# Conditioning panels of an adaLN hybrid layer: how they ride between the weight granules of a two-layer step

## What was changed

The conditioning panels ride in other places. In the mixing stage of layer 0, 24 panels ride on 240 granules (the input projection and most of the output projection), one in ten granules, in two halves of two units, after granules 2 and 7 of the ten. In layer 1 there are 16, one in fourteen granules, halves after granules 2 and 9. In the FFN a panel rides whole, four units in one piece, after the second granule of every sixteen: 32 panels in layer 0, over all three parts, up and down (two in the last down phase), and 8 in part 0 of layer 1. Two more slots, RAWB, hold units in the FFN. The turn comes after the following panel's first granule in the mixing stage and after the seventh granule in the FFN. It is now two ordinary float32 matmuls with ROWS as weights and nine columns STRIPS (a matrix that adds the four strips' shares), and DVE only adds the bias. After each norm the first two panels take pairs together: SHARED lists their sixteen granules, and the weights are laid out in that order; two granules are split in the norm after each pair from the third on. The six convolutions of the LRU branch move to later granules. SP waits, ahead of the FFN's loads, for the GLA states to be written (RAWB lies where they were).

```diff
-ADA_MIX, ADA_PART0, ADA_PART1 = 96, 32, 64
-ADA_AT = (2, 3, 5, 6)
+RIDE, RIDING, RIDE_FIRST = (5, 7), (24, 16), (16, 72)
+FFN_RIDING, FFN_FIRST = (32, 8), (40, 88)
+SHARED = [(panel, k) for k in range(6) for panel in range(2)] + [(panel, k) for panel in range(2) for k in (6, 7)]
...
+        RAWB = at("RAWB", [P, 2, 4, 256], f32, m_at + 66304)
+        ADA_SUM, ADA_T, ADA_T2 = PS[:, 7, 0:256], PS[:, 7, 256:288], PS[:, 6, 0:32]
...
+            def ada(slot, a, i=0, step=0, after=None):
+                if after is not None:
+                    sp.wait_ge(ada_used, i * step + after)
+                tile = (RAWA if slot < 2 else RAWB)[:, slot % 2]
+                sp.dma_start(tile, unit_of(w_ada, i * step + a)).then_inc(ada_loaded[slot], 16)
...
+                def panels(n, i=0):
+                    step, u = 4 * RIDE[l], m + 4
+                    for j in range(4):
+                        for k in range(RIDE[l]):
+                            main(u, i, step)
+                            u += 1
+                            if k in (0, RIDE[l] // 2 + (1 - l)):
+                                for v in range(2):
+                                    unit = n + 4 * j + v + (2 if k else 0)
+                                    new = l == 0 and isinstance(i, int) and unit < a + 2
+                                    ada(v, unit, i, 16, None if new else unit if unit == a else unit - 1)
...
+                sp.wait_ge(state_out, l * 128 + 128)
+                sp.wait_ge(mix_ready, l * 8 + 8)
+                sp.wait_ge(ada_used, 4 * FFN_FIRST[l])
+                with sp.Fori(0, FFN_RIDING[l]) as i:
+                    for u in range(8):
+                        main(m + 127 + u, i, 8)
+                        if u < 4:
+                            ada(u, a + u, i, 4, a + u - 3)
...
@@ ScalarE: norm, and one iteration of the up-projection
-                    if 3 <= i < 7:
-                        his(l, 0, first + i - 3, 1)
+                    if i >= 2 and n:
+                        if i == 4:
+                            ada_rows(FFN_FIRST[l])
+                        his(l, 0, G_FFN + 2 * i, 2)
+                    elif i >= 2:
+                        upto(l, 2 * i + 2 - LOOK)
...
+                    def up_panels(i):
+                        if riding:
+                            ada_rows(n_up, i)
+                        his(l, i * 2, G_UP[p] + LOOK + 4, 4)
+                        act.wait_ge(split_used, i * 16 + used(l, G_UP[p] + 8))
+                        evacuate_up(i, 0)
+                        his(l, i * 2, G_UP[p] + LOOK + 8, 8)
+                        silu(i)
+                        act.wait_ge(split_used, i * 16 + used(l, G_UP[p] + 16))
+                        evacuate_up(i, 1)
+                        his(l, i * 2, G_UP[p] + LOOK + 16, 4)
+                        hidden_hi(i)
...
@@ VectorE: the sum, the norm
-                V.tensor_reduce(mod, turned.rearrange("p (b c s) -> p b s c", b=2, c=4)[:, :, 0:9, :], AX.X, ALU.add).then_inc(adt_free, 1)
-                drain()
-                V.tensor_tensor(mod, mod, bias.unsqueeze(2).broadcast_to([P, 2, 9]), ALU.add)
+                V.tensor_tensor(MOD[:, bass.ds(i * 2 + 2 * panel, 2), :], turned.rearrange("p (b s) -> p b s", b=2)[:, :, 0:9],
+                                bias.unsqueeze(2).broadcast_to([P, 2, 9]), ALU.add).then_inc(adt_free, 1)
...
-                    if 2 <= i < 6:
-                        los(l, 0, first + i - 2, 1)
+                    if i >= 2 and n:
+                        los(l, 0, G_FFN + 2 * i, 2)
+                        if i == 5:
+                            ada_sum(ADA_T2, FFN_FIRST[l])
+                    elif i >= 2:
+                        upto(l, 2 * i + 2 - LOOK)
...
-                    upto(l, 9 + 8 * (j // 2) + 2 * (j % 2))
+                    upto(l, (15, 17, 18, 20, 25, 27)[j])
...
@@ TensorE
-                    op = nc.tensor.transpose(turned[:, 128 * b:128 * b + 128], ROWS[:, 128 * b:128 * b + 128], IDENT)
+                    op = mm(turned[:, 16 * b:16 * b + 9], ROWS[:, 128 * b:128 * b + 128], STRIPS, True, True)
...
+            def ada_pair(l, k):
+                n = RIDE_FIRST[l] + k // 2
+                if k % 2 == 0:
+                    pe.wait_ge(adt_free, n)
+                for v in range(2):
+                    pe.wait_ge(ada_loaded[v], 16 * ((0, 80)[l] + k + 1))
+                    strips(RAWA, v, 2 * (k % 2) + v)
+            def ada_panel(l, n, i=0):
+                k = n - FFN_FIRST[l]
+                for u in range(4):
+                    pe.wait_ge(ada_loaded[u], i * 16 + 16 * (k + 1 + ((48, 112) if u < 2 else (0, 32))[l]))
+                    strips(RAWA if u < 2 else RAWB, u % 2, u)
...
-                    if g % 8 == 0 and 0 < g <= G_OA:
-                        ada_turn(ADA_T, ADA_ALONE + a // 4 + g // 8 - 1)
-                    if g % 8 in ADA_AT and g < G_OA:
-                        u = ADA_AT.index(g % 8)
-                        ada_unit(a + g // 8 * 4 + u, u, free=None if u else ADA_ALONE + a // 4 + g // 8)
+                    if 0 < g <= 2 * RIDE[l] * RIDING[l] and g % (2 * RIDE[l]) == 0:
+                        ada_turn(ADA_T, RIDE_FIRST[l] + g // (2 * RIDE[l]) - 1)
+                    if g < 2 * RIDE[l] * RIDING[l] and g % RIDE[l] == 2:
+                        ada_pair(l, g // RIDE[l])
...
+                    def up_panels(i, order):
+                        for g, (side, k) in enumerate(order):
+                            if k == 0:
+                                pe.wait_ge(pair_free[side], i + pair_value(l, Q_UP[p]))
+                            if p == 0:
+                                pe.wait_ge(hn_ready, l * 32 + (16 + 2 * k + 2))
+                            granule(l, i * 2, G_UP[p] + g, side, (2 * k, 2 * k + 1), HH, HL, k == 0, k == 7, FULL)
+                            if riding and g == 1:
+                                ada_panel(l, n_up, i)
+                            if riding and g == 6:
+                                ada_turn(ADA_T2, n_up, i)
...
+                                    if riding and l + 1 < DEPTH and (j, g) == (0, 1):
+                                        ada_panel(l, n_up + n, i)
+                                    if riding and l + 1 < DEPTH and (j, g) == (0, 6):
+                                        ada_turn(ADA_T2, n_up + n, i)
```

More of the change, by code:

```diff
@@ L144, in build @@
         WLO = new("WLO", [P, 4, 2, 256], f32r)
-        CST = new("CST", [P, 305], f32)
+        CST = new("CST", [P, 314], f32)
         PAR = new("PAR", [P, DEPTH, N_PAR], f32)
@@ L231, in build @@
         raw_loaded = [sem(f"raw_loaded{i}") for i in range(4)]
-        ada_loaded = [sem(f"ada_loaded{i}") for i in range(2)]
+        ada_loaded = [sem(f"ada_loaded{i}") for i in range(4)]
         ada_used = sem("ada_used")
@@ L432, in _ @@
-                for u in range(2):
-                    main(rest + u)
-                rest += 2
-                with sp.Fori(0, (m + UNITS - rest) // 4) as i:
-                    for u in range(4):
-                        main(rest + u, i)
+                def panels(n, i=0):
[9 more added lines that the diff above has]
+                                    ada(v, unit, i, 16, None if new else unit if unit == a else unit - 1)
@@ new lines, in _ @@
+                if l == 0:
+                    panels(a)
+                    with sp.Fori(1, RIDING[l] // 4) as i:
+                        panels(a, i)
+                else:
+                    with sp.Fori(0, RIDING[l] // 4) as i:
+                        panels(a, i)
+                for u in range(4 + RIDING[l] * RIDE[l], 127):
+                    main(m + u)
+                sp.wait_ge(state_out, l * 128 + 128)
+                sp.wait_ge(mix_ready, l * 8 + 8)
+                sp.wait_ge(ada_used, 4 * FFN_FIRST[l])
@@ new lines, in _ @@
+                a = 4 * FFN_FIRST[l]
+                with sp.Fori(0, FFN_RIDING[l]) as i:
[3 more added lines that the diff above has]
+                            ada(u, a + u, i, 4, a + u - 3)
+                rest = 127 + 8 * FFN_RIDING[l]
+                for u in range(rest, rest + (UNITS - rest) % 4):
+                    main(m + u)
+                rest += (UNITS - rest) % 4
+                if rest < UNITS:
+                    with sp.Fori(0, (UNITS - rest) // 4) as i:
+                        for u in range(4):
+                            main(m + rest + u, i)
@@ L781, in _ @@
+                    if p == 0:
+                        up_shared()
+                    with act.Fori(1 if p == 0 else 0, n) as i:
+                        up_panels(i)
                     if k == 4:
-                        with act.Fori(0, 8) as i:
-                            his(l, i, G_DOWN[p] + LOOK + 4)
+                        with act.Fori(0, 4) as i:
+                            if riding and l + 1 < DEPTH:
+                                ada_rows(n_up + n, i)
+                            his(l, i * 2, G_DOWN[p] + LOOK + 4, 16)
```

(8 more changed lines are left out.)

289 lines of the change are left out of this document (126 added, 163 removed).

## What the kernel has to compute

```python
for l in range(DEPTH):
    mod = silu(c) @ w_ada[l] + b_ada[l]                  # 2048 -> 6 * 2048, for each of 9 sequences
    sh1, sc1, g1, sh2, sc2, g2 = split(mod, 6)
    hn = rmsnorm(x, norm1_g[l]) * (1 + sc1) + sh1
    z = hn @ w_in[l]                                     # GLA, RG-LRU and retention heads, side by side
    x = x + g1 * (concat(gla(z), rglru(z), retention(z)) @ w_out[l])
    hn = rmsnorm(x, norm2_g[l]) * (1 + sc2) + sh2
    u = causal_conv3(hn @ w_up[l])                       # 2048 -> 2 * 5632
    x = x + g2 * ((silu(u[gate]) * u[val]) @ w_down[l])
y = rmsnorm(x, final_g)
```

## Where the time went without the edit

| | |
|---|---|
| median of the runs shown (3) | 3660.3 us (3660.27 to 3662.57) |
| the profiled execution | 3662.12 us |
| its span, first to last instruction | 3660.3 us |
| mean granted TensorE clock | 0.964 |
| data moved | 646.99 MB, 177 GB/s over the span |

### Its profile

One profiled execution on the slowest core, in us unless ns is written; L12 is line 12 of the kernel. 1 busy time (PEld: TensorE's weight loads), 2 busy tenths in 40 slices (PEclk: granted clock), 3 DMA queues, 4 the chain that ended last, 5 costly groups with the idle time before them and its releaser, 6 DMA issues.

```text
span 3660.3 us, 66060 instructions
## 1 busy us (share of the span) xinstructions
PE 3449.8 (94%) x23748; PEld 3098.7 (85%) x23748; DVE 1979.0 (54%) x3987; ACT 1492.7 (41%) x2516; POOL 36.3 (1%) x72
## 2 busy tenths in 40 slices
PE   5799999998999999999998899999989999999997
PEld 2468888887999978899996788878979999999997
DVE  0444354556665455556655443555666656664665
ACT  1343344434554333334444433444454434443443
POOL 1000000000000000000000000000000000000000
PEclk9699999988999999999998999999999999999999
DMA  8646555534554566544454566553445544444443
GB/s 297 241 176 228 205 203 170 170 116 137 202 198 157 189 221 228 205 146 148 152 173 149 197 211 207 183 185 123 151 150 198 194 145 149 149 149 150 149 155 113
DMA packets 175528, 646.99 MB, mean 177 GB/s; under 512 B 19792, under 2 KB 19920, under 8 KB 175120
## 3 DMA queue, kind: packets, MB, share of 16 engines
q1 hardware_dynamic: 168192, 612.44, 48.6%
q0 software_dynamic: 7184, 32.43, 2.6%
HBM read 630.31 MB, written 14.49 MB: 176 GB/s over the span
## 4 chain that ended last, share of the span: by engine, by line
PE 83%; DMA 5%; DVE 4%; ACT 3%; DVEq 2%; issue 1%; ACTq 1%; SPq 0%; POOL 0%; POOLq 0%
PE PS L1235 81%; DMA RAWA<-in_w_ada 3%; DMA RAW<-in_w_ada 2%; PE PS L1239 2%; DVE WLO L813 1%; DVEq L803 1%; ACT WHI L532 1%; PE PS L1277 0%; ACTq L519 0%; DVE ST L1151 0%; ACTq L523 0%; DMA KD<-in_k_kd 0%; ACT NT L631 0%; DVEq L806 0%; PE PS L1336 0%
## 5 line engine op out<-in xcount | busy, mean ns | idle before, releaser
L813 DVE TENSOR_TENSOR WLO<-RAW,WHI 128x512 fp32r<-128x512 f32 x1568 | 1059.6, 690 | 1243.6 <-ACT WHI L532 1214.9
L532 ACT ACTIVATE WHI<-RAW 128x512 fp32r<-128x512 f32 x1568 | 984.4, 631 | 1695.1 <-PE PS L1235 1684.9
L1235 PE MATMUL PS<-HH,WHI 128*128 128x320 f32 (+2 forms) x4864 | 1573.3, 323 | 62.3 <-DVE HL L883 49.4
L1235 PE MATMUL PS<-HH,WLO 128*128 128x320 f32 (+2 forms) x4864 | 1523.0, 313 | 0.0
L1235 PE MATMUL PS<-HL,WHI 128*128 128x320 f32 (+2 forms) x4864 | 1522.8, 313 | 0.0
L1235 PEld LDWEIGHTS PS<-HH,WHI 128*128 128x128 f32 (+2 forms) x4864 | 924.4, 190 | 196.5 <-issue 162.5
L1235 PEld LDWEIGHTS PS<-HL,WHI 128*128 128x128 f32 (+2 forms) x4864 | 927.0, 191 | 0.0
L1235 PEld LDWEIGHTS PS<-HH,WLO 128*128 128x128 f32 (+2 forms) x4864 | 926.0, 190 | 0.0
L1235 PE MATMUL PS<-MH,WHI 128*128 128x320 f32 x1408 | 436.0, 310 | 6.6 <-DVE ML L1206 4.8
L1235 PE MATMUL PS<-ML,WHI 128*128 128x320 f32 x1408 | 435.4, 309 | 0.0
L1235 PE MATMUL PS<-MH,WLO 128*128 128x320 f32 x1408 | 435.4, 309 | 0.0
(11 more groups left out here) (234 smaller groups left out, 1845.3 us busy)
## 6 DMA issues: line engine op xcount, KB each, us to landing
RAW<-in_w_main SPq DMA_DIRECT2D x784, 512.0 KB, 3.3
RAWA<-in_w_ada SPq DMA_DIRECT2D x320, 512.0 KB, 4.1
RAW<-in_w_ada SPq DMA_DIRECT2D x64, 512.0 KB, 5.0
out_gla<-ST POOLq DMA_DIRECT2D x8, 648.0 KB, 4.1
out_ret<-RST POOLq DMA_DIRECT2D x8, 576.0 KB, 4.7
ST<-in_st_gla POOLq DMA_DIRECT2D x8, 576.0 KB, 5.9
RST<-in_st_ret POOLq DMA_DIRECT2D x8, 512.0 KB, 7.2
X<-in_x POOLq DMA_DIRECT2D x4, 640.0 KB, 9.0
```

The costliest lines, as they stand in the source:

```text
L532: A(WHI[:, g % 4], RAW[:, s, half:half + 2, :], ACT.Copy).then_inc(hi_ready, 1)
L813: V.tensor_tensor(WLO[:, g % 4], RAW[:, s, half:half + 2, :], WHI[:, g % 4].bitcast(f32), ALU.subtract).then_inc(split_ready, 1)
L1235: return nc.tensor.matmul(out, w, x, start=start, stop=stop)
```

## A guess before measuring

TensorE, busy 94% of the span, was taken as the bound. The terms 57.8 - 19.7 + 19.0 + 27.4 + 11 + 0 - 8 summed to 87.5 us off 3660.3, giving 3573, range 3550 to 3600.

## Measured

Change in run time: -2.5%.

The kernel before took 3660.3 us (3660.0 to 3662.6, 4 runs) and the changed one 3568.2 us (3566.8 to 3571.2, 4 runs): a ratio of 0.975, with an interval of 0.973 to 0.977. The profiled execution of the changed kernel took 3568.93 us, its span is 3567.1. The forecast was 3573.

What follows compares the result with a forecast made beforehand.

Steps and rivals of the forecast that it cites:

- pieces: Conditioning strips outside the norm stretches: halves at 1.19 and whole panels at 2.05 replace single units; saves 57.8 us.
- turn: Panel turn as ordinary float32 matmuls: 0.47 us against 0.21, at 76 turns outside the norms; 19.7 us lost.
- two turns in an iteration: Part 1 of layer 0: second turn's wait for VectorE, 2.37 us in each of eight iterations, goes; 19.0 us gained.
- norms, pairs shared: Stretches after the four norms: 43.0 us in mixing and 44.2 in the FFN with shared pairs; 27.4 us gained.
- loads: TensorE's waits for conditioning units in mixing: layer 1 gets back 11 us, layer 0 gains 0.
- retaken by waits on VectorE: GLA levels in mixing: a sixth of the lost strip time, 8 us, comes back as KP waits.
- The stated range: Whole kernel: 3550 to 3600 us, from the terms' bounds added with half their width each way.
- The rival that the strips drain after each unit: Conditioning strips: pieces are no cheaper than single units; 3631 us, chance 0.06.
- The stall in part 1: Layer 0's FFN iterations with two panels: TensorE idle before the second turn; eight times 2.37, 19.0 us gained.
- slower rival: Layer 0's mixing: each of 24 second pieces waits on loads, 3.7 us or more; worst 3789 us, chance 0.03.
- the rival by which VectorE and ScalarE take the freed time: Mixing stages: two thirds of the strip gain, 30 us instead of 8, lost to waits; 3595 us, chance 0.13.

Runs made afterwards that it cites:

- the second run of the changed kernel: The changed kernel, unedited, run again beside the repeated transposes version: 3569.4 us, ratio 0.9762 to the kernel before.
- the experiment with the first sum earlier: Kernel before, with VectorE taking the first sum of a part 1 iteration in layer 0 after four low splits, not eight: 3643.2 us, ratio 0.9949.
- with transposes: Changed kernel with the turn made by two transposes again and VectorE summing the four shares: 3551.0 us, and 3553.4 when run again.
- the kernel with single FFN units: Changed kernel with 36 of the 40 FFN panels in four single units again, turn after granule 10: 3591.3 us, ratio 0.9831.
- with early loads: Changed kernel with the second half's two loads in layer 0's mixing issued one main unit earlier: 3551.6 us, ratio 0.9711.
- with both: Changed kernel with both the turn by transposes and the earlier loads in layer 0's mixing: 3541.9 us, ratio 0.9687.
- with quarter loads: Changed kernel with mixing-stage conditioning loads, except layer 0's first four panels, bringing a quarter unit; later modulation not computed: 3555.2 us, ratio 0.9712.
- unshared: Changed kernel without shared pairs after the norms, splits and LRU convolutions back in plain order: 3592.7 us, ratio 0.9815.

## Looking back

### Why the prediction was right

Each term of the sum against what measured it:

| term | forecast | measured |
|---|---|---|
| pieces | 57.8 | 30.66 and 31.65 an iteration: 0.99 a panel; 1.19 a half; 57.8 stands |
| turn | -19.7 | -0.20 to -0.23 each; if all 76 pay it: -15 to -17.5 |
| two turns in an iteration | 19.0 | 18.8, and about 3 of dips |
| norms, pairs shared | 27.4 | 21.6 |
| loads | 11 | 3.2 in layer 0, 8.5 in layer 1 |
| retaken by waits on VectorE | -8 | KP +0.2 and -1.7, MOD +4.1 |

The last two rows are waits as the traces count them (layer 0: 11.1 to 7.9, layer 1: 11.2 to 2.7; KP from 10.8 to 11.0 and to 9.0, the first from the earlier trace rows, and 10.7 in layer 1 before; MOD in layer 1 from 0.9 to 5.0). With them the measured terms are 57.8 - 16 + 21.8 + 21.6 + 11.7 - 2.6 = 94.3 us; the spans differ by 93.2. That it closes so well is partly luck. Behind their norms the two mixing stages of the changed kernel's profile ran 12.5 us longer and 13.6 shorter at the lower clock than those of the kernel before, which is worth +6 and -7 us (last section) and cancels in the sum; no term of the forecast holds either. By the second run of the changed kernel the four differences are -15.9, -23.8, -41.7 and -8.0, and layer 1's mixing misses its term of -45.6 from the other side. The stated range is also a little narrower than its recipe: the bounds, added with half their width each way, give 3546 to 3607 and not 3550 to 3600.

**Pieces** held to the hundredth in the FFN: four units in a row cost one way in and out, at 0.33, also between granules. A half costs what was said too, where its data is there. In layer 1's mixing the last matmul before one starts at 1904.50, the piece at 1904.74, the next granule at 1905.74 and its second matmul at 1905.99; over the usual 0.147 between matmuls that is 0.09 + 1.00 + 0.10 = 1.19. The rival that the strips drain after each unit has no row left.

**The turn** was sized from the nearest row, the 96-row state product with eight columns, at four records of 0.117, 0.47. In the timeline the turn starts at 945.53 and the next granule at 945.89, and that granule's second matmul starts 0.23 after its first where 0.147 is usual: 0.36 + 0.08 = 0.44. The transposes make 0.14 (965.84 to 965.98) and the same 0.08, 0.22 for the 0.21 of the forecast. So the difference is 0.22 and not 0.26: the small error lay in the new price. The Trainium skill (TensorE: Matmul & The Clock Gate, Terms) says that the transpose mode is four times faster for FP32; here the ordinary form with nine columns took twice the time of the mode with 128. So the direction of that rule held, and the fewer columns didn't win back what the mode saves; a factor at equal columns was not run. The term also took all 76 turns to be paid in full. The FFN pays them; in the mixing stage of layer 0 the experiments show no gain from the cheaper turn, since the waits for loads grow by 3 to 5 us.

**The stall in part 1** is the term that is shown best: the experiment with the first sum earlier got it without the rest of the change. Its size was read right; the dips of the clock behind the stalls were not in the sum.

**The norms** are the step that was mis-sized: "The eighth pair starts at 4.4 + 5 x 5.3 = 30.9 and its low half [...] ends at 37.0". Timeline of VectorE in the changed kernel, third pair and on, and the last low half:

```profile
141.35 0.82 DVE L907 TENSOR_TENSOR NT<-X,RS 128x640 f32<-128x640 f32 x1
...
147.89 0.82 DVE L907 TENSOR_TENSOR NT<-X,RS 128x640 f32<-128x640 f32 x1
...
153.62 0.82 DVE L907 TENSOR_TENSOR NT<-X,RS 128x640 f32<-128x640 f32 x1
...
158.90 0.82 DVE L907 TENSOR_TENSOR NT<-X,RS 128x640 f32<-128x640 f32 x1
164.18 0.82 DVE L907 TENSOR_TENSOR NT<-X,RS 128x640 f32<-128x640 f32 x1
...
175.00 0.82 DVE L902 TENSOR_TENSOR HL<-NT,HH 128x640 fp32r<-128x640 f32 x1
```

The fifth and sixth pairs take 5.28 (158.90 to 164.18), as worked out, and the seventh 5.46. But the third pair, which begins at 141.35, takes 6.54 and the fourth 5.73. In the timeline of ScalarE the second split of the third pair starts 1.07 late, for a slot that TensorE frees. Below it stand TensorE's first matmuls of the stage, and the windows of the third pair here and in layer 1's mixing:

```profile
144.91 0.63 ACT L523 ACTIVATE WHI<-RAW 128x512 fp32r<-128x512 f32 x1
146.61 0.63 ACT L523 ACTIVATE WHI<-RAW 128x512 fp32r<-128x512 f32 x1 [1.07 <-PE PS L1286]
...
141.53 0.61 PE L1286 MATMUL PS<-HH,WHI 128*128 128x320 f32 x1 [9.19 <-DVE HL L902]
...
142.20 0.47 PE L1286 MATMUL PS<-HH,WLO 128*128 128x320 f32 x1
142.47 0.47 PE L1286 MATMUL PS<-HH,WHI 128*128 128x320 f32 x1
```

```profile
141.35:147.89 6.54, 6.36 (x35) 0.77 0.14 56
1896.69:1904.36 7.67, 7.49 (x35) 0.64 0.00 0
```

The forecast had named a wait of a split for its slot and put it at 0.6 to 1.9, once, at the fourth split and because of the piece. In the mixing stages that wait isn't there (the third and fourth splits run without a gap, 151.76 to 152.90), and in the FFN it is 0.27. The wait that matters is another, at the second split, before any piece: this split needs the slot of the second granule, and TensorE, which has just idled for 9.19 us, runs its first matmuls at the lower clock, 0.27 apart where 0.147 is usual. The lower the clock over the third pair, the longer the pair: 6.54, 7.14, 7.32 and 7.67 us at 0.77, 0.69, 0.68 and 0.64 in the four stretches, 1.3 to 2.4 over the period of 5.28. The forecast had the slow start in view as a delay of TensorE, but not as a delay of the splits, which wait for TensorE. No run tests this by an edit; it is read from the four stretches. In the first stretch the third and fourth pairs together lose 1.26 + 0.45 = 1.7 us (the 0.45 is mostly a gap of 0.52 on VectorE that waits for nothing the profile shows), and the last low half ends 38.8 after the start and not at 37.0. For the four stretches 43.0 and 44.2 were forecast in each layer and 44.3, 44.8, 45.2 and 44.9 measured, 4.8 too long in all; the other 1.0 is that layer 1's stretches of before were not those of layer 0 (53.1 and 46.8 for 52.6 and 48.3). The mixing stages won 8.3 and 7.9 for 9.6, the FFNs 3.5 and 1.9 for 4.1.

**Loads.** Layer 1 went as argued. For layer 0 the forecast said late by about 1.4 for a third of the panels, 11 us. Measured are 7.9 us in 11 waits, of up to 1.5; the reasoning by SP's queue (asked for 1.53 after a granule's end, due four granules later) is shown by the kernel in which one main unit's earlier place ends all of them. The forecast said that the first "cannot be asked for earlier"; it could be, for 5 to 6 us at equal clock with the new turn and 13 to 14 with transposes. Of the **slower rival** nothing is seen: it needed 3.7 us for each of 24 second halves. Nor of the rival by which VectorE and ScalarE take the freed time: the two mixing stages together are 61.3 us shorter, and 57.6 in the second run.

**Waits on VectorE.** "I let a sixth of it [...] come back" was the wrong place: the waits on KP grew by 0.2 us in layer 0 and fell by 1.7 in layer 1. What grew is the wait of a panel's first half on the previous panel's sum, in layer 1. Timeline of TensorE and VectorE there:

```profile
2222.18 2.96 DVE L1105 TENSOR_TENSOR_SCAN BC<-KEEP,DE 96x320 f32<-96x320 f32 x4
...
2226.35 0.68 DVE L835 TENSOR_TENSOR WLO<-RAW,WHI 128x512 fp32r<-128x512 f32 x1
2226.95 0.17 DVE L844 TENSOR_TENSOR MOD<-PS,PAR 128x18 f32<-128x18 f32 x1
...
2227.17 1.94 PE L1286 MATMUL PS<-RAWA,CACT 128*32 128x256 f32 x16 [3.48 <-DVE MOD L844]
```

A sum of 0.17 us stands on VectorE behind four scans, what follows them and a split, and TensorE waits 3.48 us for it. With a quarter of the bytes loaded the longest such wait was 5.0, as it was in the second run of the changed kernel, so it is no matter of loads. A place for the sum ahead of the scans was not tried.

### What to carry to other kernels

Work that rides between other work on TensorE pays its way in and out at each piece; price one piece and several in a row from the trace, and make pieces as large as slots and due times let them be. A load that is asked for one position too late can cost a wait at each of its places, and here the order on the issuing queue was free to change: try that before taking the wait as given. When the period of a chain of engines is forecast, work out its first turns by themselves and at the clock that they will run at: a slot wait there moves everything behind it. And before the difference of two stages is put down to an edit, compare the time that each spent at the lower clock.

### What the runs showed of the hardware that was not expected

The same instructions ran at different clocks in kernels alike up to there. Windows of the changed kernel; the 95 records of the first line are those of 333.51 to 345.29 in the kernel with single FFN units, quoted above.

```profile
335.21:350.85 15.64, 15.64 (x95) 0.73 0.47 168
...
320.00:330.00 10.00, 10.00 (x82) 1.00 0.42 148
330.00:335.21 5.21, 5.21 (x37) 1.00 0.70 252
335.21:340.00 4.79, 4.79 (x45) 1.00 0.54 169
340.00:345.00 5.00, 5.00 (x30) 0.73 0.50 189
345.00:350.85 5.85, 5.85 (x24) 0.50 0.38 148
```

One took 15.64 us, at a clock of 0.73, and the other 11.78 at 1.00. The fall from 1.00 (2.4 GHz) to 0.50 (1.2 GHz) came after 20 us in which TensorE was recorded busy without a gap, with many small matmuls among them. What sets such falls off was not settled. They come and go in one and the same kernel. The mixing stage of layer 1 in the two profiles of the changed kernel, the same 4454 records each:

```profile
1892.32:2575.88 683.56, 647.18 (x4454) 0.96 0.47 165
```

```profile
1889.47:2580.33 690.86, 652.55 (x4454) 0.95 0.48 163
```

What the clock costs can be worked out from the traces: a stretch at a mean clock c has spent a share 2 x (1 - c) of its time at the lower level, and a busy engine needs nearly half of that time less at the upper one (matmuls start 0.27 us apart at the lower and 0.147 at the upper). The table takes each mixing stage from the end of its norm stretch (where TensorE waits, so the clock costs less), adds up the time at the lower clock from windows of 10 us, and takes half of it off. The last column is an estimate worked out in this way.

| mixing stage behind its norm stretch | length, us | of it at the lower clock | length less half of that |
|---|---|---|---|
| layer 0: before, and with the first sum earlier | 678.2, 689.2 | 60.1, 80.4 | 648.2, 649.0 |
| layer 0: changed, twice, and with single FFN units | 674.2, 670.4, 664.4 | 72.6, 68.2, 52.5 | 637.9, 636.3, 638.2 |
| layer 0: with early loads | 657.9 | 52.3 | 631.7 |
| layer 0: with transposes, twice | 666.4, 670.3 | 53.4, 63.7 | 639.7, 638.5 |
| layer 0: with both | 654.9 | 58.4 | 625.7 |
| layer 1: before, and with the first sum earlier | 679.5, 674.5 | 62.4, 52.7 | 648.3, 648.1 |
| layer 1: changed, twice, and with early loads | 638.4, 645.4, 638.6 | 48.8, 62.2, 49.0 | 614.0, 614.3, 614.1 |
| layer 1: with quarter loads | 641.5 | 69.2 | 606.9 |
| layer 1: unshared | 646.5 | 62.2 | 615.4 |

Within a row the kernels run the stage with the same work; they differ by up to 11 us in its length and by 2 us or less in the last column. (The single FFN units in layer 1, 610.9, are the one exception, 3 us off.) So without this correction a mixing stage tells less than 10 us here, and with it about 3, while FFN iterations at full clock took 30.65 to 30.67 each in both profiles of the changed kernel.
